# Half of the memory's value projection moved from ahead of the output projection to both sides of the last turn of the norm behind it

## The chip, the cores and the metric

One core of one Trainium2 chip runs the whole program. The time is device microseconds of one execution on that core; of three executions of the kernel before, the median is 1890.99 us (1888.59 to 1893.0).

## The reference, cut to what matters

The program is two transformer blocks of 512 tokens by 1024 channels in float32. In the first block a mixed convolution and dilated attention is followed by an output projection, then by cross attention to a memory of 256 tokens, then by a mixture of experts; the second block (forgetting attention, a state space layer, experts) comes behind it. The part that is touched:

```
x = x + mixed @ w_out[l]
h = rms_norm(x, xattn_norm_g[l])
m = rms_norm(mem, mem_norm_g[l])
x = x + memory_cross_attention(h, m, w_xq[l], w_xk[l], w_xv[l], w_xo[l])
```

The cross attention takes its queries from h (w_xq), and its keys and values from the memory m (w_xk, w_xv). Neither keys nor values depend on the output projection. The state space layer of the second block needs matrices (called H and G here) that depend on weights alone; GpSimd computes them during the first block.

## The kernel before

Each engine runs one instruction list, written out by hand in stages; semaphores order the engines against one another, and `end_stage` is a barrier of TensorE, ScalarE and VectorE. Nothing is scheduled by a planner. A matrix product of one tile is `accumulate` (line 261): for float32 eight products over the channels, 128 x 128 by 128 x 512, each of them two matmul instructions in the trace.

Weights of 2 MB (1024 rows by 512 columns of one matrix) come through a ring of four slots, in the order of the list `chunks`. SyncE issues the load of entry j as soon as entry j - 4 has been released (`w_used0`), in that order.

The stages around the change, on TensorE:

- `mem_pe`, the memory stage: 8 tiles of keys (w_xk), the turn of the convolution's part (`conv_mix_pe`), then 4 tiles of values (two column halves c of w_xv by two token tiles t), which ScalarE copies to `vx`; then the barrier.
- `resnorm_pe("r3", "n5", ...)`, the output projection and the norm n5 behind it. Column half b = 0 for four token tiles, then b = 1 for four token tiles. As soon as tile t has both halves, VectorE adds it to x (line 1476), ScalarE takes the sum of squares (line 1422), VectorE makes a variance of it (line 1495), GpSimd takes its power of -0.5 (line 1460), VectorE and ScalarE scale half a tile each (lines 1399 and 1394), and TensorE turns the tile (line 1381). `turn(t - 1)` stands inside tile t, behind its k = 5, so the turns of tiles 0 to 2 lie within the projection's own matmuls. `turn(3)` comes last, ahead of it `keep_busy(2, 2)`, four filling matmuls (line 268).
- `xattn_pe`: the queries, 8 tiles (w_xq), which need all four turned tiles; then the barrier, then the 16 steps of the cross attention. In every second step pair it also needs a G unit of GpSimd (`g_ready`), and in each fourth step the Hq loads that GpSimd issues (line 1154), for the matmuls of line 1174.

GpSimd's list in this stretch is `s5_matrices_pool`: it waits for VectorE's scalars (line 1060), then eight H units (lines 1104 to 1115, each ending in a DMA of its result), then the power for tile 0 of n5, a wait for the H units' DMAs and for all memory values, then eight G units (lines 1128 to 1148) with the powers for tiles 1 to 3 at the head of units 1 to 3, then the Hq loads:

```
resnorm_pool("n5", 0, 1)
for b in range(2):
    pool.wait_ge(S(f"h_out{b}"), 16 * 4)
pool.wait_ge(S("m4_sum"), since("m4_sum") + 12)
for u in range(8):
    Q, f0 = u // 2, 2 * (u % 2)
    if 1 <= u < T:
        resnorm_pool("n5", u, u + 1)
```

The G units write their intermediate results (`G_tmp`) over the memory's transpose `memT`, which the value projection reads; so they wait for it.

Of the kernel before, what the change touches and what calls it, by code (L numbers as in the profile page):

```python
# [8 lines left out]
P = 128  # L9
# [8 lines left out]
T = SEQ // P  # L18
KD = D // P
MEM = 256  # L20
MT = MEM // P
# [61 lines left out]
def shared_semaphores():  # L83

    shared = {}
    total = {}

    for tag, tiles in (("n1", 4), ("n4", 2), ("nm", 4), ("n5", 0), ("n6", 0), ("n7", 0), ("n9", 0)):
        names = (("sumsq", tiles), ("var", 1), ("rstd", 1), ("xn", tiles), ("turned", KD))
        if tag == "n1":  # L90
            names = (("sumsq", T), ("var", T), ("rstd", T), ("xn", T), ("turned", T))
        if tag == "n4":
            names = (("sumsq", MT), ("var", 1), ("rstd", 1), ("xn", MT), ("turned", 4))
        if tag == "nm":
            names = (("sumsq", 1), ("var", 1), ("rstd", 1), ("xn", T), ("turned", 2))
        if not tiles:
            names = (("sumsq", 2 * T), ("var", T), ("rstd", T), ("xn", T), ("turned", T))
        for what, n in names:
            shared[f"{tag}_{what}"] = (f"norm_{what}", total.get(what, 0))
            total[what] = total.get(what, 0) + n  # L100

    counts = {}
    for tag, n in (("n1", 0), ("a1", HEADS * T), ("n5", 0), ("x5", MEM_HEADS * T), ("n6", 0), ("n7", 0), ("f2", 8 * T), ("n9", 0)):
        if not n:
            for what, family, m in (("added", "masked", T if tag == "n7" else 2 * T), ("xa", "probs", T),
                                    ("hd", "pT", T), ("ha", "out", 1 if tag == "n7" else T)):
                if tag == "n1" and what in ("added", "xa"):
                    continue
                shared[f"{tag}_{what}"] = (f"attn_{family}", counts.get(family, 0))
                counts[family] = counts.get(family, 0) + m  # L110
            continue
        for what in ("scores", "masked", "probs", "turned", "pT", "rden", "pv", "out"):
            if tag == "x5" and what in ("masked", "rden"):
                continue
            shared[f"{tag}_{what}"] = (f"attn_{what}", counts.get(what, 0))
            if what in ("pv", "out"):
                counts[what] = counts.get(what, 0) + {"a1": HEADS // 2, "x5": KD, "f2": H2 // 2}[tag]
            else:
                counts[what] = counts.get(what, 0) + n
    shared["x5_norm"] = ("a1_norm", HEADS * T * 2 // 3)  # L120
    shared["x5_max"] = ("a1_sq", HEADS // 2)
    for t in range(T):
        shared[f"xback_{t}"] = (f"x_tile_{t}", 16)

    for family, tags in (("sum", (("g1", 24), ("m4", 12), ("r3", 8), ("q5", 8), ("r5", 8), ("u", 4), ("glu", 4),
                                  ("fox", 12), ("mx", 32), ("r8", 8))),
                         ("out", (("g1", 24), ("m4", 12), ("fox", 12)))):
        base = 0
        for tag, n in tags:
            shared[f"{tag}_{family}"] = (f"dense_{family}", base)  # L130
            base += n

    for what, n in (("gexp", 2), ("gshift", 1), ("hmid", 16 * T), ("logits", T), ("onehot", T), ("ranks", T + 1),
                    ("slots", 3), ("table", 2), ("xinit", 16 * T), ("egate", 1), ("gtab", 1), ("gslot", 1)):
        shared[f"{what}9"] = (f"{what}6", n)
    shared["wr9_in"] = ("wr6_in", 16)
    for g in range(NG):
        shared[f"yadd9_{g}"] = (f"yadd6_{g}", 16 * EG)
    for what, family, first, n in (("lt", "sp_exp", 3, T), ("lsum", "k_done", 4, T), ("rowtok", "sp_ang", 1, 1),
                                   ("planned", "sp_tab", 1, 1)):  # L140
        shared[f"{what}6"] = (family, first)
        shared[f"{what}9"] = (family, first + n)

    for what, n in (("up", NE), ("silu", NE), ("hready", NE), ("hturned", NE), ("hTready", NE), ("ysum", NE),
                    ("yready", NE), ("xturned", NE // 2), ("xready", NE // 2)):
        shared[f"{what}9"] = (f"{what}6", n)
    for q in range(4):
        shared[f"xg9_{q}"] = (f"xg6_{q}", 16 * NE // 2 // 4)
    for i in range(6):
        shared[f"w9_{i}"] = (f"w6_{i}", (16 if i % 2 else 32) * len(range(i // 2, NE, 3)))  # L150

    for slot in range(RING):
        shared[f"w_landed1_{slot}"] = (f"w_landed0_{slot}", 16 * 16 // RING)
    shared["w_used1"] = ("w_used0", 16)
    return shared
# [23 lines left out]
def build(nc, a, out):  # L179
    es = ExitStack()  # L180
    with es:
# [91 lines left out]
        def dense(name, w, c0, c1):  # L273
            chunks.append((name, w, c0, c1))

        w_in = a["w_in"][0]
        for c in range(6):
            dense(f"in{c}", w_in, 512 * c, min(512 * c + 512, IN1))
        for nm in ("w_xk", "w_xv", "w_out", "w_xq", "w_xo"):
            for c in range(2):  # L280
                dense(f"{nm}{c}", a[nm][0], 512 * c, 512 * c + 512)
        n_first = len(chunks)
        w2i = a["w_in_2"][0]
        dense("u", w2i, 1544, 2056)
# [621 lines left out]
        def mem_pe(pe):  # L906
            for c in range(2):
                arrived(pe, f"w_xk{c}")
                for i in range(4):
                    f = 4 * c + i  # L910
                    last = accumulate(ps[:, f, 0:MEM], [(weight(f"w_xk{c}")[:, k, i * P:i * P + P], memT[:, k, :])
                                                        for k in range(KD)])
                    last.then_inc(S("m4_sum"), 1)
                pe.wait_ge(S("m4_sum"), since("m4_sum") + 4 * (c + 1))
                pe.sem_inc(S("w_used0"), 1)
            conv_mix_pe(pe)
            for c in range(2):
                arrived(pe, f"w_xv{c}")
                for t in range(MT):
                    g = 8 + 2 * c + t  # L920
                    pe.wait_ge(S("m4_out"), since("m4_out") + g - 7)
                    last = accumulate(ps[:, g - 8, :], [(memT[:, k, t * P:t * P + P], weight(f"w_xv{c}")[:, k, :])
                                                        for k in range(KD)])
                    last.then_inc(S("m4_sum"), 1)
                pe.wait_ge(S("m4_sum"), since("m4_sum") + 8 + 2 * (c + 1))
                pe.sem_inc(S("w_used0"), 1)
            end_stage("pe", pe)

        def mem_act(act):
            s5_scalars_act(act)  # L930
            for g in range(12):
                act.wait_ge(S("m4_sum"), since("m4_sum") + g + 1)
                if g < 8:
                    nc.scalar.copy(kx[:, g, :], ps[:, g, 0:MEM]).then_inc(S("m4_out"), 1)
                    if g == 7:
                        conv_mix_act(act)
                else:
                    c, t = (g - 8) // 2, g % 2
                    nc.scalar.copy(vx[:, t, c * 512:c * 512 + 512], ps[:, g - 8, :]).then_inc(S("m4_out"), 1)
            end_stage("act", act)  # L940

        zeros = work[:, WORK - D:WORK]
# [120 lines left out]
        def s5_matrices_pool(pool):  # L1063
# [52 lines left out]
                               spare[:, 3072 + 1152 * (u % 2):4224 + 1152 * (u % 2)].rearrange("p (f n) -> p f n", f=2)  # L1116
                               ).then_inc(S(f"h_out{u % 2}"), 16)

            resnorm_pool("n5", 0, 1)
            for b in range(2):  # L1120
                pool.wait_ge(S(f"h_out{b}"), 16 * 4)
            pool.wait_ge(S("m4_sum"), since("m4_sum") + 12)
            for u in range(8):
                Q, f0 = u // 2, 2 * (u % 2)
                if 1 <= u < T:
                    resnorm_pool("n5", u, u + 1)
                if u < 4:
                    op(nc.gpsimd.memset(spare[:, 3072 + 1024 * u:4096 + 1024 * u], 0.0))
                if u == 4:
# [66 lines left out]
        def xattn_pe(pe):  # L1196
            pe.wait_ge(S("n5_hd"), since("n5_hd") + T)
            pe.wait_ge(S("n5_ha"), since("n5_ha") + T)
            for c in range(2):
                arrived(pe, f"w_xq{c}")  # L1200
                for i in range(4):
                    last = accumulate(ps[:, 4 * c + i, :], [(weight(f"w_xq{c}")[:, k, i * P:i * P + P], hT[:, k, :])
                                                            for k in range(KD)])
                    last.then_inc(S("q5_sum"), 1)
                pe.wait_ge(S("q5_sum"), since("q5_sum") + 4 * (c + 1))
                pe.sem_inc(S("w_used0"), 1)
# [109 lines left out]
        def resnorm_pe(r, n, src, names, part, m=None):  # L1316
# [48 lines left out]
                pe.sem_inc(S(f"w_used{part}"), 1)  # L1365
            if m:
                logits(2)
            turn(3)
            if m:
                lsum(2)  # L1370
                logits(3)
                lsum(3)
# [41 lines left out]
        def resnorm_act(r, n, gain, m=None):  # L1414
# [31 lines left out]
                        act.dma_start(acc(m)[t * P:t * P + P, :], x[:, t, :]).then_inc(S(f"xinit{m}"), 16)  # L1446
            if m:
                keep_logits(2)
            turned_act(n, 3, gain)
            if m:  # L1450
                keep_logits(3)
                act.wait_ge(S(f"gshift{m}"), since(f"gshift{m}") + 1)
# [1571 lines left out]
```

## Time and profile before

| what | us |
|---|---|
| median of three runs | 1890.99 |
| the profiled execution: its span | 1891.0 |
| TensorE busy (matmuls) | 1656.6 (88%) |
| GpSimd busy | 407.8 (22%) |
| VectorE busy | 504.4 (27%) |
| ScalarE busy | 329.6 (17%) |

The span runs from the first to the last instruction of one profiled execution; it equals the runs' median, so nothing lies around it that would have to be added. The names PE, DVE, ACT, POOL and SP in the profile are TensorE, VectorE, ScalarE, GpSimd and SyncE. A row of a timeline gives the start, the duration, the line of the kernel, the operation with its operands, and in brackets how long the engine stood idle ahead of it and what released it.

### The profile page before, as it was taken

How to read it: one execution, taken by the hardware profiler on the slowest of the kernel's cores; microseconds unless marked ns; L12 is line 12 of the kernel's file. 1: busy time of each engine (PE TensorE's matmuls, PEld its weight loads, DVE VectorE, ACT ScalarE, POOL GpSimd, SP SyncE). 2: the span in 40 equal slices, each digit the busy share in tenths (PEclk: the TensorE clock that was granted, in tenths of full speed). 3: DMA queues.
4: the chain of work that ended last, by engine and by line, in shares of the span. 5: the costliest groups of instructions: out<-in, count | busy, mean ns of one | idle time of the engine just before them, and what ended most of it. 6: DMA issues, size and time to landing. Idle time of an engine off the chain costs nothing.

```text
span 1891.0 us, 18404 instructions
## 1 busy us (share of the span) xinstructions
PE 1656.6 (88%) x6984; PEld 789.9 (42%) x6984; DVE 504.4 (27%) x1201; ACT 329.6 (17%) x704; POOL 407.8 (22%) x411
## 2 busy tenths in 40 slices
PE   8999889999898987877777779999899998998775
PEld 4445446444544332222222235544444444554432
DVE  4665766020324211000000021614300015311110
ACT  3002551021311000000000030313400013111111
POOL 0122543982201111111111110015201001122222
PEclk9999999999997998999998989999999998999898
DMA  8122004512646999999999755941031246999993
GB/s 314 47 89 101 11 1 151 197 64 98 218 185 246 376 414 419 417 419 416 419 420 416 309 182 135 257 112 45 1 89 56 78 190 247 377 397 399 403 404 123
DMA packets 101717, 436.94 MB, mean 231 GB/s; under 512 B 15656, under 2 KB 23496, under 8 KB 75392
## 3 DMA queue, kind: packets, MB, share of 16 engines
q1 hardware_dynamic: 58896, 299.03, 41.9%
q10 hardware_dynamic: 24272, 105.99, 13.7%
q0 software_dynamic: 18464, 30.76, 5.9%
q8 instruction: 57, 0.93, 0.2%
q14 instruction: 28, 0.23, 0.0%
HBM read 414.19 MB, written 40.91 MB: 241 GB/s over the span
## 4 chain that ended last, share of the span: by engine, by line
PE 52%; DMA 28%; DVE 7%; POOL 4%; issue 3%; ACT 3%; PEldq 0%; SPq 0%; ACTq 0%; PEld 0%; POOLq 0%; DVEq 0%
PE ps L261 26%; DMA ring<-in_w 17%; PE ps L1771 9%; DMA kept<-in_w_expert_up 5%; PE ps L1355 4%; DMA work<-hmid,rowtok 3%; PE ps L1787 2%; DMA ring<-in_w_expert_up 2%; PE ps L2262 2%; PE ps L779 1%; PE ps L764 1%; PE ps L738 1%; PE ps L1762 1%; PE ps L483 1%; POOL ring L1112 1%
## 5 line engine op out<-in xcount | busy, mean ns | idle before, releaser
L1771 PE MATMUL ps<-ring,work 128*64 128x256 f32 (+1 forms) x1472 | 274.1, 530 | 59.4 <-DMA ring<-in_w 36.4
L261 PE MATMUL ps<-kept,ring 128*128 128x512 f32 x640 | 277.8, 593 | 3.0 <-ACT kept L524 1.4
L1771 PEld LDWEIGHTS ps<-ring,work 128*64 128x64 f32 x1472 | 116.4, 150 | 220.4 <-issue 127.9
L1890 DVE TENSOR_TENSOR work<-work,ps 128x256 f32<-128x256 f32 (+1 forms) x64 | 22.7, 355 | 613.5 <-ACT work L1849 581.6
L261 PEld LDWEIGHTS ps<-kept,ring 128*128 128x128 f32 x640 | 121.0, 190 | 154.9 <-issue 151.8
L1787 PE MATMUL ps<-ring,work 128*64 128x512 f32 x544 | 129.6, 611 | 27.2 <-issue 26.2
L1937 POOL DMA_INDIRECT hres<-work,rowdst x33 | 51.7, 1567 | 434.5 <-ACT work L1859 434.2
L1771 PE MATMUL ps<-kept,work 128*64 128x512 f32 (+1 forms) x640 | 116.2, 519 | 32.6 <-DMA kept<-in_w 22.2
L261 PE MATMUL ps<-ring,kept 128*128 128x512 f32 (+1 forms) x320 | 125.0, 550 | 0.3 <-PE ps L261 0.3
L1355 PE MATMUL ps<-ring,kept 128*128 128x512 f32 x256 | 112.9, 595 | 1.7 <-ACTq L245 1.4
L1849 ACT ACTIVATE work<-ps 128x256 f32<-128x256 f32 (+1 forms) x64 | 21.1, 330 | 447.2 <-PE ps L1771 447.2
L1937 POOL DMA_INDIRECT out<-work,rowdst x33 | 51.9, 1574 | 187.4 <-ACT work L1859 186.2
L1771 PEld LDWEIGHTS ps<-kept,work 128*64 128x64 f32 x640 | 48.3, 145 | 102.6 <-issue 50.5
L1859 ACT ACTIVATE work<-ps,gslot 128x512 f32<-128x512 f32 x64 | 44.0, 687 | 249.8 <-PE ps L1787 249.8
L261 PEld LDWEIGHTS ps<-ring,kept 128*128 128x128 f32 x320 | 60.4, 190 | 62.4 <-issue 60.4
L1787 PEld LDWEIGHTS ps<-ring,work 128*64 128x64 f32 x544 | 40.3, 139 | 84.1 <-issue 82.5
L1355 PEld LDWEIGHTS ps<-ring,kept 128*128 128x128 f32 x256 | 47.5, 190 | 59.8 <-issue 56.8
L1787 PE MATMUL ps<-kept,work 128*64 128x512 f32 x240 | 57.3, 612 | 11.2 <-issue 11.2
L1355 PE MATMUL ps<-ring,work 128*128 128x512 f32 x128 | 56.9, 596 | 2.4 <-POOL work L2810 2.2
L261 PE MATMUL ps<-ring 128*128 128x512 f32 x128 | 55.3, 592 | 0.0
L621 DVE SCALAR_TENSOR_TENSOR ring<-ring,cols 128x512 f32<-128x512 f32 x60 | 54.4, 949 | 0.6
L2803 DVE TENSOR_TENSOR work<-work,ps 128x512 f32<-128x512 f32 x16 | 11.0, 689 | 149.3 <-PE ps L261 149.3
(459 smaller groups left out, 1905.6 us busy)
## 6 DMA issues: line engine op xcount, KB each, us to landing
ring<-in_w SPq DMA_DIRECT2D x46, 2048.0 KB
kept<-in_w SPq DMA_DIRECT2D x21, 2048.0 KB, 8.1
ring<-in_w ACTq DMA_DIRECT2D x20, 2048.0 KB
ring<-in_w_in SPq DMA_DIRECT2D x13, 2048.0 KB, 14.6
ring<-in_w_expert_gate SPq DMA_DIRECT2D x24, 1024.0 KB, 24.0
ring<-in_w_expert_up SPq DMA_DIRECT2D x24, 1024.0 KB, 32.1
kept<-in_w ACTq DMA_DIRECT2D x9, 2048.0 KB, 26.3
ring<-in_w_expert_down ACTq DMA_DIRECT2D x18, 1024.0 KB, 33.4
```

Source lines behind the costliest of these rows:

```text
L261: last = nc.tensor.matmul(out_, l, r, start=i == 0, stop=i == len(pairs) - 1)
L483: nc.tensor.matmul(ps[:, 6 + f % 2, :], perm, raw(f), start=True, stop=True).then_inc(S("swapped"), 1)
L621: ins = dve.scalar_tensor_tensor(cacc[:, c, :], cpad[:, c, j:j + SEQ], w, cacc[:, c, :], ALU.mult, ALU.add)
L738: nc.tensor.matmul(ps[:, (i + m) % 4, :], q1[r, h // 2, t * P:t * P + P], k1[r, h // 2, :], start=True, stop=True).then_inc(S("a1_scores"), 1)
L1355: last = nc.tensor.matmul(ps[:, b * T + t, :], src(k)[:, t * P:t * P + P], weight(nm)[:, k, :], start=k == 0, stop=k == KD - 1)
L1771: last = nc.tensor.matmul(ps[64 * hf:64 * hf + 64, bank, 0:ff].rearrange("p (w n) -> p w n", w=2), xT[:, k, :], up[:, :, k * ff + hf * hw: ...
L1787: last = nc.tensor.matmul(ps[64 * hf:64 * hf + 64, bank, :], hT_[:, i % nch, 64 * (i // nch):64 * (i // nch) + 64], down[:, i, hf * 512:hf ...
L1849: nc.scalar.activation(gb[:, i % 2, 0:hw], ps[:, i % 2, 0:hw], ACT.Silu).then_inc(S(f"silu{m}"), 1)
L1859: nc.scalar.activation(yb[:, j % 4, :], ps[:, 6 + j % 2, :], ACT.Identity, scale=gslot[:, expert(j):expert(j) + 1]).then_inc(S(f"yready{m} ...
L1890: dve.tensor_tensor(hb[:, i % 2, 0:hw], gb[:, i % 2, 0:hw], ps[:, i % 2, hw:ff], ALU.mult).then_inc(S(f"hready{m}"), 1)
L1937: return pool.indirect_dma_start(out=by_half(acc(m)), out_offset=bass.IndirectOffsetOnAxis(ap=rows_, axis=0), in_=src, in_offset=None, bou ...
L2262: last = nc.tensor.matmul(ps[64 * q:64 * q + 64, s2, :], hs[:, k, 2 * s2 + q, :], weight("u")[:, k, :], start=k == 0, stop=k == KD - 1)
```

## The change

In the memory stage TensorE now computes only the first column half of the values. The second half's two tiles are put into `resnorm_pe` for r3, one on each side of `turn(3)`: tile 0 behind the last matmul of the output projection and ahead of `keep_busy(2, 2)` and the turn, tile 1 behind the turn. They go to the PSUM banks 4 and 5, and ScalarE copies them out on both sides of its own part of the last turn. The order of the weight ring changes with it: both halves of w_out come ahead of the second half of w_xv. On GpSimd all four powers of n5 come ahead of the G units, and the G units wait for the late values. The queries' second column half waits for the two late copies.

```diff
--- before.py
+++ after.py
@@ -122,9 +122,9 @@
     for t in range(T):
         shared[f"xback_{t}"] = (f"x_tile_{t}", 16)
 
-    for family, tags in (("sum", (("g1", 24), ("m4", 12), ("r3", 8), ("q5", 8), ("r5", 8), ("u", 4), ("glu", 4),
+    for family, tags in (("sum", (("g1", 24), ("m4", 10), ("r3", 8), ("q5", 8), ("r5", 8), ("u", 4), ("glu", 4),
                                   ("fox", 12), ("mx", 32), ("r8", 8))),
-                         ("out", (("g1", 24), ("m4", 12), ("fox", 12)))):
+                         ("out", (("g1", 24), ("m4", 10), ("fox", 12)))):
         base = 0
         for tag, n in tags:
             shared[f"{tag}_{family}"] = (f"dense_{family}", base)
@@ -276,9 +276,9 @@
         w_in = a["w_in"][0]
         for c in range(6):
             dense(f"in{c}", w_in, 512 * c, min(512 * c + 512, IN1))
-        for nm in ("w_xk", "w_xv", "w_out", "w_xq", "w_xo"):
-            for c in range(2):
-                dense(f"{nm}{c}", a[nm][0], 512 * c, 512 * c + 512)
+        for nm, c in (("w_xk", 0), ("w_xk", 1), ("w_xv", 0), ("w_out", 0), ("w_out", 1), ("w_xv", 1),
+                      ("w_xq", 0), ("w_xq", 1), ("w_xo", 0), ("w_xo", 1)):
+            dense(f"{nm}{c}", a[nm][0], 512 * c, 512 * c + 512)
         n_first = len(chunks)
         w2i = a["w_in_2"][0]
         dense("u", w2i, 1544, 2056)
@@ -914,29 +914,41 @@
                 pe.wait_ge(S("m4_sum"), since("m4_sum") + 4 * (c + 1))
                 pe.sem_inc(S("w_used0"), 1)
             conv_mix_pe(pe)
-            for c in range(2):
-                arrived(pe, f"w_xv{c}")
-                for t in range(MT):
-                    g = 8 + 2 * c + t
-                    pe.wait_ge(S("m4_out"), since("m4_out") + g - 7)
-                    last = accumulate(ps[:, g - 8, :], [(memT[:, k, t * P:t * P + P], weight(f"w_xv{c}")[:, k, :])
-                                                        for k in range(KD)])
-                    last.then_inc(S("m4_sum"), 1)
-                pe.wait_ge(S("m4_sum"), since("m4_sum") + 8 + 2 * (c + 1))
+            arrived(pe, "w_xv0")
+            for t in range(MT):
+                pe.wait_ge(S("m4_out"), since("m4_out") + t + 1)
+                memory_values(t, 0, t).then_inc(S("m4_sum"), 1)
+            pe.wait_ge(S("m4_sum"), since("m4_sum") + 10)
+            pe.sem_inc(S("w_used0"), 1)
+            end_stage("pe", pe)
+
+        def memory_values(bank, c, t):
+
+            return accumulate(ps[:, bank, :], [(memT[:, k, t * P:t * P + P], weight(f"w_xv{c}")[:, k, :])
+                                               for k in range(KD)])
+
+        def later_values_pe(pe, t):
+            if t == 0:
+                arrived(pe, "w_xv1")
+            pe.wait_ge(S("n5_added"), since("n5_added") + T + t + 1)
+            memory_values(4 + t, 1, t).then_inc(S("late_values"), 1)
+            if t:
+                pe.wait_ge(S("late_values"), 2)
                 pe.sem_inc(S("w_used0"), 1)
-            end_stage("pe", pe)
+
+        def keep_late_values(act, t):
+            act.wait_ge(S("late_values"), t + 1)
+            nc.scalar.copy(vx[:, t, 512:1024], ps[:, 4 + t, :]).then_inc(S("late_kept"), 1)
 
         def mem_act(act):
             s5_scalars_act(act)
-            for g in range(12):
+            for g in range(8):
                 act.wait_ge(S("m4_sum"), since("m4_sum") + g + 1)
-                if g < 8:
-                    nc.scalar.copy(kx[:, g, :], ps[:, g, 0:MEM]).then_inc(S("m4_out"), 1)
-                    if g == 7:
-                        conv_mix_act(act)
-                else:
-                    c, t = (g - 8) // 2, g % 2
-                    nc.scalar.copy(vx[:, t, c * 512:c * 512 + 512], ps[:, g - 8, :]).then_inc(S("m4_out"), 1)
+                nc.scalar.copy(kx[:, g, :], ps[:, g, 0:MEM]).then_inc(S("m4_out"), 1)
+            conv_mix_act(act)
+            for t in range(MT):
+                act.wait_ge(S("m4_sum"), since("m4_sum") + 9 + t)
+                nc.scalar.copy(vx[:, t, 0:512], ps[:, t, :]).then_inc(S("m4_out"), 1)
             end_stage("act", act)
 
         zeros = work[:, WORK - D:WORK]
@@ -1116,14 +1128,12 @@
                                spare[:, 3072 + 1152 * (u % 2):4224 + 1152 * (u % 2)].rearrange("p (f n) -> p f n", f=2)
                                ).then_inc(S(f"h_out{u % 2}"), 16)
 
-            resnorm_pool("n5", 0, 1)
+            resnorm_pool("n5")
             for b in range(2):
                 pool.wait_ge(S(f"h_out{b}"), 16 * 4)
-            pool.wait_ge(S("m4_sum"), since("m4_sum") + 12)
+            pool.wait_ge(S("late_values"), MT)
             for u in range(8):
                 Q, f0 = u // 2, 2 * (u % 2)
-                if 1 <= u < T:
-                    resnorm_pool("n5", u, u + 1)
                 if u < 4:
                     op(nc.gpsimd.memset(spare[:, 3072 + 1024 * u:4096 + 1024 * u], 0.0))
                 if u == 4:
@@ -1198,6 +1208,8 @@
             pe.wait_ge(S("n5_ha"), since("n5_ha") + T)
             for c in range(2):
                 arrived(pe, f"w_xq{c}")
+                if c:
+                    pe.wait_ge(S("late_kept"), MT)
                 for i in range(4):
                     last = accumulate(ps[:, 4 * c + i, :], [(weight(f"w_xq{c}")[:, k, i * P:i * P + P], hT[:, k, :])
                                                             for k in range(KD)])
@@ -1365,7 +1377,11 @@
                 pe.sem_inc(S(f"w_used{part}"), 1)
             if m:
                 logits(2)
+            if r == "r3":
+                later_values_pe(pe, 0)
             turn(3)
+            if r == "r3":
+                later_values_pe(pe, 1)
             if m:
                 lsum(2)
                 logits(3)
@@ -1446,7 +1462,11 @@
                         act.dma_start(acc(m)[t * P:t * P + P, :], x[:, t, :]).then_inc(S(f"xinit{m}"), 16)
             if m:
                 keep_logits(2)
+            if r == "r3":
+                keep_late_values(act, 0)
             turned_act(n, 3, gain)
+            if r == "r3":
+                keep_late_values(act, 1)
             if m:
                 keep_logits(3)
                 act.wait_ge(S(f"gshift{m}"), since(f"gshift{m}") + 1)
```

## Rows read from the trace of the kernel before

**Rows 1.** The profile's page: span, and the chain that ended last by engine.

```profile
span 1891.0 us, 18404 instructions
...
PE 52%; DMA 28%; DVE 7%; POOL 4%; issue 3%; ACT 3%; PEldq 0%; SPq 0%; ACTq 0%; PEld 0%; POOLq 0%; DVEq 0%
```

**Rows 2.** The chain that ended last in order of time: start us, us, what.

```profile
316.51 0.61 POOL ring L1085
...
401.83 0.69 POOL ring L1146
```

**Rows 3.** Timeline of PE: start us, us, engine, line, operation, [idle before, releaser].

```profile
312.93 13.90 PE L261 MATMUL ps<-ring,work 128*128 128x512 f32 x32
...
341.82 27.73 PE L1355 MATMUL ps<-ring,kept 128*128 128x512 f32 x64 [0.71 <-ACTq L245]
...
381.79 1.04 PE L1381 MATMUL ps<-ident,kept 128*128 128x128 f32 x8
...
398.51 1.88 PE L1355 MATMUL ps<-ring,kept 128*128 128x512 f32 x4
400.70 1.95 PE L268 MATMUL ps<-ident 128*128 128x512 f32 x4 [0.30 <-PE ps L1355]
404.48 1.09 PE L1381 MATMUL ps<-ident,kept 128*128 128x128 f32 x8 [1.82 <-DVE kept L1399]
406.85 13.54 PE L261 MATMUL ps<-kept,ring 128*128 128x512 f32 x31 [1.28 <-DVE kept L1410]
```

**Rows 4.** Timeline of POOL (GpSimd), H units, powers and first G units.

```profile
328.51 0.80 POOL L1115 DMA_DIRECT2D ssm_h<-ring  x1 [0.30 <-POOL ring L1113]
...
377.68 0.75 POOL L1115 DMA_DIRECT2D ssm_h<-ring  x1 [0.30 <-POOL ring L1113]
378.77 0.58 POOL L1460 TENSOR_TENSOR st<-st,halves 128x1 f32<-128x1 f32 x1 [0.34 <-DVE st L1495]
381.42 0.95 POOL L1128 MEMSET ring<- 128x1024 f32 x1 [2.07 <-issue]
```

**Rows 5.** Timelines of DVE, then of ACT, around two of norm n5's tiles.

```profile
378.46 0.21 DVE L1495 TENSOR_SCALAR st<-st 128x1 f32<-128x1 f32 x1 [0.79 <-ACT junk L1422]
...
403.28 1.14 DVE L1399 TENSOR_SCALAR kept<-kept,st 128x512 f32<-128x512 f32 x1 [1.09 <-POOL st L1460]
...
379.38 0.72 ACT L1394 ACTIVATE kept<-kept,st 128x512 f32<-128x512 f32 x1 [0.95 <-POOL st L1460]
```

**Rows 6.** Timeline of ACT, the copy of the first half's last tile.

```profile
326.87 0.58 ACT L939 COPY work<-ps 128x512 f32<-128x512 f32 x1 [6.28 <-PE ps L261]
```

**Rows 7.** Timeline of the SP queue: waits of the weight loads end here.

```profile
297.53 14.57 SPq L335 DMA_DIRECT2D ring<-in_w_out  x2
...
462.53 53.79 SPq L1952 DMA_DIRECT2D ring<-in_w  x4
543.13 34.96 SPq L1957 DMA_DIRECT2D ring<-in_w  x2
```

**Rows 8.** Windows: stretch, busy us of each engine, PEclk, DMA share, GB/s.

```profile
809.00:811.00 2.00, 2.00 (x6) 0.73 (x8) 0.00 (x0) 0.00 (x0) 0.00 (x0) 0.50 1.04 440
...
815.00:817.00 2.00, 2.00 (x12) 0.58 (x10) 0.00 (x0) 0.00 (x0) 0.00 (x0) 1.00 1.02 388
```

**Rows 9.** Timeline of PE, bursts of 32 expert matmuls.

```profile
791.06 7.07 PE L1771 MATMUL ps<-ring,work 128*64 128x512 f32 x32
...
808.96 9.94 PE L1771 MATMUL ps<-kept,work 128*64 128x512 f32 x32 [5.87 <-DMA kept<-in_w]
...
840.59 7.09 PE L1771 MATMUL ps<-ring,work 128*64 128x512 f32 x32 [3.48 <-DMA ring<-in_w]
```

**Rows 10.** Timeline of POOL, first Hq loads behind the last G unit.

```profile
436.19 1.58 POOL L1154 DMA_DIRECT2D work<-ssm_h  x2 [0.59 <-POOL kept L1146]
```

**Rows 11.** One line's instructions (line 1154): issue to landing.

```profile
DMA to landing us min/median/max: 4.3/5.1/8.8
```

**Rows 12.** Timeline of PE, first use of the Hq loads.

```profile
471.28 1.09 PE L1174 MATMUL ps<-work,ring 128*32 128x256 f32 x16
```

## The prediction

> **What bounds the kernel now.** I read the page first: one core, a span of 1891.0 us, and a chain of which 52% is TensorE, 28% DMA, only 4% GpSimd [rows 1]. An average of that kind doesn't tell what one stage is worth, so I next read the chain in order of time around the change. There the reader is to see that from 316.51 to past 401.83 us, beside the whole output projection, the chain is not on TensorE: it runs through GpSimd, lines 1085 to 1146 [rows 2], goes on to GpSimd's power for norm n5 (line 1460), which released VectorE's scaling of tile 3 at 403.28 [rows 5], and only with that comes back to TensorE, at 404.48. Third, TensorE's timeline: first half of the value projection 312.93 to 326.83, the second up to 0.71 us ahead of 341.82, output projection 341.82 to 400.39, with the turn of tile 0 at 381.79, then idle 1.82 us before the turn of tile 3 and 1.28 us before the queries, which start at 406.85 [rows 3]. So TensorE waits here for 3.10 us only, and it is the wait that the change means to fill.
>
> Fourth, and decisive, GpSimd's own timeline [rows 4]. It is one queue, in program order. The eight H units (lines 1104 to 1115) end one every 7.02 us: the first issue on line 1115 is at 328.51, the eighth at 377.68, so (377.68 - 328.51) / 7. Behind the eighth stands the power for tile 0 of norm n5. It started at 378.77, and it was released by VectorE's line 1495, which started at 378.46 [rows 4, 5]. GpSimd was free at 377.68 + 0.75 = 378.43. So the norm of tile 0 and the end of the H units come within 0.3 us of one another today: GpSimd is free just in time. From power to turn takes 378.77 to 379.38 (power, and the start of ScalarE behind it), 0.72 (ScalarE's half, the longer here) [rows 5], and about 0.06 to TensorE (tile 3's last half ended at 403.28 + 1.14 = 404.42, its turn began at 404.48 [rows 3, 5]): ready at 380.16, 1.6 us before TensorE came to it at 381.79.
>
> **The change, part by part.**
>
> *The half that leaves the memory stage.* Its two tiles go, and the stage ends behind the first half: 312.93 + 13.90 = 326.83. ScalarE's copy of the last tile (0.58 us, at 326.87 [rows 6]) and the hand-over of the stage (0.71 us [rows 3]) stay. The output projection starts at 327.54 instead of 341.82, 14.28 us earlier. Its weights don't hold it: with the new order w_out0 is one place earlier in the ring and w_out1 takes the place that w_out0 had, whose load was issued at 297.53 [rows 7], 58 us before it is needed.
>
> *What that wins on TensorE.* All steps to the turn of tile 0 move by the same 14.28 us: TensorE comes to it at 381.79 - 14.28 = 367.51. But the H units don't move. They stand behind VectorE's scalars, on which GpSimd's line 1085 starts at 316.51 [rows 2], and nothing in the change touches these; the units still end at 378.43. The power for tile 0 can start at about 378.53 (0.1 us for the release), and by the path above the turn is ready at 378.53 + 1.39 = 379.92. TensorE then stands for 379.92 - 367.51 = 12.4 us in the middle of the output projection. Of the 14.28 us, 381.79 - 379.92 = 1.87 are left. The later powers no longer wait behind G units, but tiles 1 and 2 were turned without any idle time before, so nothing comes of it.
>
> *The clock behind that stand.* The trace of before has no stand of that length whose price can be read; the nearest rows are TensorE's waits for expert weights. After an idle 5.87 us the next 32 matmuls took 9.94 us, against 7.07 us for the same 32 without a gap; the granted clock was 0.50 behind that gap, the lower level of 1.2 GHz, and 1.00 from 815 us on, some 6 us later [rows 8, 9]. After an idle 3.48 us they took 7.09. So the cost of a 12.4 us stand lies between 0 and 2.87 us as far as these rows reach; I take the 2.87 of the longest gap, to which the stand is nearest. The Trainium skill ("TensorE: Matmul & The Clock Gate", Part 1) says that the ramp penalty is under 1% of a typical span and should not be fitted to a count of cold matmuls. By that advice the term is dropped and the sum is 1900.2 instead of 1903.1; the row at 808.96 has a price for it, so I keep it.
>
> *The rest of the output projection.* From the turn of tile 0 to the last matmul: 381.79 to 398.51 + 1.88 = 400.39, so 18.60 us [rows 3]. It now ends at 379.92 + 18.60 + 2.87 = 401.39.
>
> *The half that is added.* In TensorE's order it does not lie beside the wait but around it: tile 0 of it ahead of tile 3's turn, with the four filling matmuls of line 268 still behind it, tile 1 after the turn. Each is 16 matmuls of the form that took 13.90 us for 32, so 6.95 us. From the last matmul to the queries: 0.30 (hand-over) + 6.95 + 1.95 (line 268) + 1.09 (turn) + 6.95 + 0.30 (wait for its own sum) = 17.54 us [rows 3]. Before it was 406.85 - 400.39 = 6.46. The 3.10 us of idle time vanish under this, but 13.9 us of matmuls went in. The queries start at 401.39 + 17.54 = 418.93.
>
> *Sum.* 418.93 - 406.85 = **12.1 us later**; as terms: -1.87 (left of the move) + 2.87 (clock) + 11.08 (17.54 - 6.46).
>
> *ScalarE's two late copies* (0.58 us each) stand behind tile 2's turn and behind tile 3's. The first is done while TensorE runs line 268 and the turn; the second while the queries' first half runs (27.7 us for 64 matmuls of this form [rows 3]), long before its banks 4 and 5 are wanted. Cost nothing; without that cover 0.6 us.
>
> *GpSimd's G units* now wait for the late values (they write over the memory's transpose), 418.63 instead of 381.42. Before they ran from 381.42 to 436.19 - 0.59 = 435.60 [rows 4, 10], with three powers of n5 among them, 0.58 us each by the row of tile 0's [rows 4], 1.7 us together; without these 52.5 us. They end at 471.1, and the pair of Hq loads follows at 471.7 (0.59 us later, as before), the second one issued about 0.8 us after the first [rows 10]. Loads of line 1154 took 4.3 to 8.8 us to land [rows 11]: 476.0 for the first at best, 481.3 for the second at worst. The first matmuls that need them (line 1174) are at 471.28 + 12.08 = 483.36 [rows 12]. Before, the margin was over 25 us; it is now 2 to 7. Hidden, so nothing, but this is what is late next.
>
> *SyncE's loads.* w_xo1 now waits for the late half: issued at 418.6, wanted when w_xo0 is done with, 543.13 before [rows 7], over 100 us later. The expert loads start on the queries' end (462.53 before [rows 7]) and on later events of the cross attention, all of which move by the same 12.1 us. So I see nothing behind the change that takes the loss up again.
>
> **The rivals.** The forecast is the sum: 1891.0 + 12.1 = 1903.1 us. The profiled span equals the runs' median (1890.99), so nothing has to be shifted.
>
> *A. The clock costs nothing* (as after the 3.48 us gap): 1903.1 - 2.87 = 1900.2. For it: one row of its kind. Against: the stand is twice as long as the gap of 5.87 us, which did cost [rows 9].
>
> *B. The G units end too late.* If a Hq load takes longer than about 11 us from its issue, or the G units start some 2 us after their release (such an "issue" gap of 2.07 us stands ahead of the first one today [rows 4], there covered by the wait for the H loads), the cross attention waits for GpSimd: 1 to 3 us more, 1905. It decides from a landing at 483.4 on.
>
> *C. Not slower: nothing holds tile 0.* If GpSimd had its power for tile 0 done by 366 us, the output projection would run through: last matmul at 400.39 - 14.28 = 386.11, queries at 386.11 + 17.54 = 403.65, 3.2 us earlier, 1887.8, which is within the 0.2% (3.8 us) that a measurement of this kernel can tell from no change. This is the change doing what its words say. For it: the idle 3.10 us are there. Against: the eight H units would have to end 12 us sooner, or the power be issued among them, and neither is in the diff.
>
> *D. The loss is taken up by the expert stage*, where DMA is the bound: about 1891 to 1896. Against: its loads start on TensorE's events, which all move.
>
> **How the numbers follow.** Forecast 0.70, A 0.12, B 0.10, C 0.05, D 0.03. Range: from A less 2 us of measurement, 1898, to B's upper end, 1906. Faster by over 0.2%: 0.02 (C with more won than I count). Within 0.2%: 0.05 (the rest of C, most of D). Slower: 0.93.
>
> **What would show it.** Right: TensorE idle for some 12 us ahead of line 1381's first turn, released by ScalarE or VectorE, these by GpSimd's power right behind the last H unit at about 378.5; a granted clock of 0.5 for some microseconds behind it; the queries' first matmul at about 419; G units from about 419 to 471; first Hq loads landing ahead of line 1174. Wrong: H units that end earlier than 378, a turn of tile 0 near 368, or an idle time ahead of the first line 1174 that is put down to a DMA.

## The result: slower by half a per cent

| kernel | median us | runs | ratio to before, 95% interval |
|---|---|---|---|
| before | 1892.36 | 20 | |
| changed | 1902.95 | 20 | 1.0051 [1.0040, 1.0062] |

By the ratio the change costs 9.7 us of 1892.36, with an interval from 7.6 to 11.7. The prediction said 12.1.

The profiled execution of the changed kernel has a span of 1899.3 us, that of before 1891.0. These two spans are not what the change costs: single executions of the kernel before lie between 1886 and 1904 us, and the changed kernel's profile reached the memory stage 5.5 us earlier (its first value matmul is at 307.42, before it was 312.93 [rows 3]). So I compare one stretch inside each profile: **from the first matmul of the values to the first matmul of the queries**. Before it is 406.85 - 312.93 = 93.92 us [rows 3], changed 412.48 - 307.42 = 105.06: 11.14 us more.

TensorE's timeline of the changed kernel, to be read beside [rows 3] (the output projection is line 1367 now and the turns are line 1397):

```profile
307.42 13.90 PE L261 MATMUL ps<-ring,work 128*128 128x512 f32 x32
322.03 27.73 PE L1367 MATMUL ps<-ring,kept 128*128 128x512 f32 x64 [0.71 <-ACTq L245]
349.91 12.25 PE L1367 MATMUL ps<-ring,kept 128*128 128x512 f32 x28
374.48 1.94 PE L1397 MATMUL ps<-ident,kept 128*128 128x128 f32 x8 [12.31 <-ACT kept L1410]
376.21 8.76 PE L1367 MATMUL ps<-ring,kept 128*128 128x512 f32 x16
...
393.42 1.88 PE L1367 MATMUL ps<-ring,kept 128*128 128x512 f32 x4
395.61 7.11 PE L261 MATMUL ps<-ring,work 128*128 128x512 f32 x16 [0.30 <-PE ps L1367]
402.55 1.88 PE L268 MATMUL ps<-ident 128*128 128x512 f32 x4
404.26 1.04 PE L1397 MATMUL ps<-ident,kept 128*128 128x128 f32 x8
405.14 7.03 PE L261 MATMUL ps<-ring,work 128*128 128x512 f32 x16
412.48 17.83 PE L261 MATMUL ps<-kept,ring 128*128 128x512 f32 x41 [0.30 <-PE ps L261]
```

The output projection does begin 14.6 us behind the values' first matmul instead of 28.9. But ahead of the first turn, inside the projection, TensorE stands for 12.31 us, and the turn's eight transposes take 1.94 us where they took 1.04. Then the two added tiles (16 matmuls each) stand around the last turn, with no idle time ahead of it.

GpSimd's timeline of the same execution (line 1127 is the H units' DMA, line 1480 the power, line 1138 the first G unit), and behind it VectorE's row for the variance of tile 0 (line 1515):

```profile
372.18 0.75 POOL L1127 DMA_DIRECT2D ssm_h<-ring  x1 [0.30 <-POOL ring L1125]
373.00 0.58 POOL L1480 TENSOR_TENSOR st<-st,halves 128x1 f32<-128x1 f32 x1
...
412.32 0.95 POOL L1138 MEMSET ring<- 128x1024 f32 x1 [14.60 <-PE ps L261]
```

```profile
358.67 0.21 DVE L1515 TENSOR_SCALAR st<-st 128x1 f32<-128x1 f32 x1 [0.79 <-ACT junk L1438]
```

The last H issue ends at 372.18 + 0.75 = 372.93 and the power for tile 0 starts 0.07 us later. Nothing released it, there is no idle time to show: its variance had been there since 358.67 + 0.21 = 358.88, 14 us earlier, and it was simply next in the queue. In [rows 4] it had waited 0.34 us for VectorE. The G units start 14.60 us behind the last power, released by TensorE's late values.

The chain that ended last, in order of time around the stand (start us, us, what):

```profile
371.13 0.76 POOL ring L1125
...
372.18 0.75 POOL ssm_h L1127
...
373.00 0.59 POOL st L1480
...
373.61 0.73 ACT kept L1410
...
374.48 1.94 PE ps L1397 x8
```

GpSimd's H unit, its DMA issue, its power, ScalarE's scaling, TensorE's turn, one behind the other with at most 0.3 us between two of them. This chain is the stand.

Windows across the stand (busy us and count of PE, PEld, DVE, ACT, POOL, then granted clock, DMA share, GB/s):

```profile
367.00:369.00 2.00, 0.00 (x0) 0.00 (x0) 0.00 (x0) 0.00 (x0) 1.92 (x4) 0.50 0.50 189
...
377.00:379.00 2.00, 2.00 (x4) 0.90 (x3) 0.15 (x1) 0.60 (x3) 0.00 (x0) 0.50 0.02 4
379.00:381.00 2.00, 2.00 (x5) 0.77 (x5) 0.75 (x1) 0.36 (x1) 0.00 (x0) 0.83 0.00 0
381.00:383.00 2.00, 2.00 (x6) 0.90 (x5) 0.70 (x2) 1.07 (x3) 0.56 (x1) 1.00 0.00 0
```

From 367 to 369 us TensorE has no matmul, and the granted clock is already 0.50, the lower level of 1.2 GHz. It is still 0.50 in the window 377 to 379, in which TensorE is busy throughout, and 1.00 from 381 us on.

### The profile page after: what moved, and what is told of

It reads as the page before. It is cut to its first block, busy times and chain, and to the rows that moved or that the text cites. A ratio compares the mean times of both kernels' runs of the same rounds, so it can differ in the third digit from the quotient of the medians.

```text
span 1899.3 us, 18405 instructions
## 1 busy us (share of the span) xinstructions
PE 1650.6 (87%) x6984; PEld 785.9 (41%) x6984; DVE 502.0 (26%) x1201; ACT 329.6 (17%) x704; POOL 407.6 (21%) x411
## 4 chain that ended last, share of the span: by engine, by line
PE 54%; DMA 27%; DVE 7%; POOL 4%; issue 3%; ACT 3%; SPq 1%; PEldq 0%; ACTq 0%; PEld 0%; DVEq 0%; POOLq 0%
PE ps L261 27%; DMA ring<-in_w 17%; PE ps L1791 9%; PE ps L1367 5%; DMA ring<-in_w_expert_up 4%; DMA kept<-in_w_expert_up 2%; PE ps L1807 2%; DMA work<-hmid,rowtok 2%; PE ps L2282 2%; PE ps L779 1%; PE ps L764 1%; SPq L1972 1%; PE ps L1782 1%; PE ps L738 1%; POOL ring L1124 1%
## 6 DMA issues: line engine op xcount, KB each, us to landing
ring<-in_w_in SPq DMA_DIRECT2D x13, 2048.0 KB, 14.6
```

## The experiments

One theory stood against several rivals. **Theory:** the power for tile 0 is stuck behind the eight H units in GpSimd's queue. **Rivals:** the turn is held by something else that the change did (the new order of the weight ring, the new order of GpSimd's powers as such, late G units), or the slow clock costs nothing. Each ratio below is to the kernel before as it ran beside that experiment: median 1892.77 us for GpSimd's order alone and for the second run without the filler, 1890.85 us for the others.

**Both powers early.** The changed kernel, with two of the four powers put among the H units:

```diff
                                ).then_inc(S(f"h_out{u % 2}"), 16)
+                if u in (5, 6):
+                    resnorm_pool("n5", u - 5, u - 4)
 
-            resnorm_pool("n5")
+            resnorm_pool("n5", 2)
```

> The changed kernel, but GpSimd issues the power for tile 0 of n5 behind the sixth H unit and that for tile 1 behind the seventh, the other two behind the eighth. Measured from the first matmul of the values' first half to the first matmul of the queries: 93.92 us before, 105.06 us changed. Theory (the power is stuck behind the H units): no idle time ahead of the first turn, the clock stays at 1.0, and the stretch falls to 90.7 us (105.06 less 12.3 of stand and 2.2 of slow clock): 14 us less than the changed kernel and 3.2 us less than before, time about 1889 where before is 1892. Rival (what holds the turn is something else, the new order of the weight ring or ScalarE's and VectorE's own queues): the stand of 12.3 us stays whatever GpSimd's order is, and the time is that of the changed kernel, 1902.

Measured: the stretch is 402.55 - 312.55 = 90.00 us, as the theory said (90.7). The time is 1889.53 us, ratio 0.9993 [0.9978, 1.0007], where the changed kernel had 1.0051. Against before it is too close to call: the stretch is 3.9 us shorter, which is within the interval, near its edge. TensorE's timeline of this run:

```profile
312.55 13.90 PE L261 MATMUL ps<-ring,work 128*128 128x512 f32 x32
...
355.04 12.26 PE L1369 MATMUL ps<-ring,kept 128*128 128x512 f32 x28
367.13 1.04 PE L1399 MATMUL ps<-ident,kept 128*128 128x128 f32 x8
...
383.49 1.88 PE L1369 MATMUL ps<-ring,kept 128*128 128x512 f32 x4
...
402.55 22.98 PE L261 MATMUL ps<-kept,ring 128*128 128x512 f32 x53 [0.30 <-PE ps L261]
```

and GpSimd's, around the first power (line 1482):

```profile
361.57 0.75 POOL L1127 DMA_DIRECT2D ssm_h<-ring  x1 [0.30 <-POOL ring L1125]
364.11 0.58 POOL L1482 TENSOR_TENSOR st<-st,halves 128x1 f32<-128x1 f32 x1 [1.79 <-DVE st L1517]
```

There is no idle time ahead of the turn at 367.13 any more. The power for tile 0 now waits 1.79 us for its variance, and the H unit behind it is late by that, which harms nobody. Nothing in the weight ring or on the other engines was touched, so the rival is out. (This profile is one of those in which GpSimd is 1.7 us further along, see the last section; the two runs without the filler, below, have the same queue without that lead, and no stand either.)

**One power early, by one H unit.** A dose between the two:

```diff
+                if u == 6:
+                    resnorm_pool("n5", 0, 1)
 
-            resnorm_pool("n5")
+            resnorm_pool("n5", 1)
```

> The changed kernel with only the power for tile 0 moved, and only ahead of the last H unit (7.0 us earlier), the others as they are. Theory: the stand ahead of the first turn shrinks from 12.3 to 5.3 us; but the power for tile 1 now stands behind the last H unit, which ends at the time at which the power for tile 0 started in the changed kernel, so turn 1 is ready some 1.5 us behind that, when TensorE has come about 7 us further: no second stand. The stretch falls by 7 us to about 98, or to 97 if a stand of 5.3 us costs less of the clock. Rival (the stand is not GpSimd's): 105, as in the changed kernel.

```profile
309.31 13.90 PE L261 MATMUL ps<-ring,work 128*128 128x512 f32 x32
...
367.80 1.66 PE L1399 MATMUL ps<-ident,kept 128*128 128x128 f32 x8 [3.74 <-DVE kept L1417]
...
404.95 20.41 PE L261 MATMUL ps<-kept,ring 128*128 128x512 f32 x47 [0.30 <-PE ps L261]
```

Measured: a stand of 3.74 us where 5.3 were expected, and a stretch of 404.95 - 309.31 = 95.64 us instead of 97 to 98. The direction is the theory's: with one H unit less ahead of the power the stand is 8.57 us shorter. Some 1.7 us of that are the start of this execution (last section), the remaining 6.9 us are about one H unit, 7.02 us. Time 1893.89 us, ratio 1.0020 [1.0008, 1.0033].

**The stand filled.** The changed kernel, with 26 matmuls of line 268 ahead of the first turn:

```diff
+                if t == 0 and n == "n5":
+                    pe.wait_ge(S("n5_added"), since("n5_added") + T)
+                    keep_busy(2, 13)
```

> The changed kernel with 26 filling matmuls (11.3 us) ahead of the first turn of n5, into a bank that nobody reads; otherwise as it is. Theory: GpSimd's power comes when it came, so the turn starts at the same place (67.1 us behind the first matmul of the values), but the granted clock stays at 1.0 through the stand and behind it; the rest of the projection takes 18.6 instead of 20.8 us and the stretch falls from 105.1 to 102.8. Rival (the slow clock costs nothing, the 20.8 us have another cause): the rest stays at 20.8 us. The time differs by about 2 us, less than one run's spread; the trace decides.

```profile
315.17 13.90 PE L261 MATMUL ps<-ring,work 128*128 128x512 f32 x32
...
369.76 11.32 PE L268 MATMUL ps<-ident 128*128 128x512 f32 x26
380.92 1.04 PE L1400 MATMUL ps<-ident,kept 128*128 128x128 f32 x8
...
397.27 1.88 PE L1370 MATMUL ps<-ring,kept 128*128 128x512 f32 x4
...
416.33 9.25 PE L261 MATMUL ps<-kept,ring 128*128 128x512 f32 x21 [0.30 <-PE ps L261]
```

Windows of this run, over the filling matmuls and behind them:

```profile
369.00:381.00 12.00, 12.00 (x30) 5.26 (x29) 0.49 (x1) 0.72 (x1) 9.70 (x14) 1.00 0.25 97
381.00:400.00 19.00, 18.70 (x63) 9.43 (x62) 5.73 (x10) 6.34 (x19) 1.11 (x2) 1.00 0.01 2
```

Measured: from the first turn to the last matmul of the projection 397.27 + 1.88 - 380.92 = 18.23 us, against 393.42 + 1.88 - 374.48 = 20.82 in the changed kernel; the turn takes 1.04 us again, and the granted clock is 1.00 in both windows. So the stand costs 2.6 us of slow clock besides its own length. The stretch is 416.33 - 315.17 = 101.16, less than the 102.8 expected: the turn came 65.75 us behind the first value matmul, not 67.1. Most of that is again the start of this execution (last section). The filling matmuls, not the power, set the turn's place here: it follows them without idle time, while GpSimd's power, at 379.08, would have let it begin at about 380.6 (the changed kernel's 374.48 - 373.00 = 1.48 us from power to turn). Time 1899.58 us, ratio 1.0042 [1.0025, 1.0058]; as expected, the time alone could not have shown it.

**GpSimd's order alone.** The kernel before, with only its powers put together:

```diff
-            resnorm_pool("n5", 0, 1)
+            resnorm_pool("n5")
 ...
-                if 1 <= u < T:
-                    resnorm_pool("n5", u, u + 1)
```

> The kernel before, with only GpSimd's part of the change: the four powers of n5 stand together behind the H units, the G units behind them (and, as before, behind the values, which are long done). Nothing moves on TensorE. Theory (the H units are the holder; behind them only tile 3's power was late, by the end of a G unit): no stand at the first turn, the last turn some 0.4 to 0.8 us earlier, the stretch from the first value matmul to the first query matmul 93.1 to 93.5 us where it was 93.92; the G units start some 21 us later and stay hidden; the time the same within 0.2%. Rival (the change's loss comes from the powers' new order, or from G units that start late): a stretch of 100 us or more, or a wait ahead of the matmuls that use the Hq loads, and a time 0.3 to 0.6% above before.

```profile
313.04 13.90 PE L261 MATMUL ps<-ring,work 128*128 128x512 f32 x32
...
403.82 1.09 PE L1379 MATMUL ps<-ident,kept 128*128 128x128 f32 x8 [1.40 <-DVE kept L1397]
406.19 19.12 PE L261 MATMUL ps<-kept,ring 128*128 128x512 f32 x44 [1.28 <-DVE kept L1408]
```

Measured: 406.19 - 313.04 = 93.15 us, 0.77 less than before; the last turn waited 1.40 us instead of 1.82. Time 1893.05 us, ratio 0.9998 [0.9981, 1.0015]. The order of the powers is no part of the loss, and neither is a start of the G units that is 21 us later: the Hq loads behind them were issued at 455.36, before at 436.19 [rows 10], and nothing waited for them. In the changed kernel the G units start 36 us later than before, counted from the first value matmul; its own trace answers for that (next section).

**Both powers early, no filler.** The first experiment, and without the four matmuls of line 268 ahead of this stage's last turn:

```diff
-                if t == 3:
+                if t == 3 and m:
                     keep_busy(2, 2)
```

> As the kernel with both powers early, and without the four filling matmuls ahead of the last turn of n5, which have nothing to fill any more when a tile of values stands there. Theory: these four lie on TensorE's path, so the stretch falls by another 1.7 to 1.95 us to about 88.9, 5 us less than before; time about 1887 where before is 1892. Rival (the last turn still waits for its norm behind the tile of values, so that the filler is covered): no difference to the kernel with the filler.

> The kernel with both powers early and no filler once more, in five more rounds, to see whether its gain holds: by the stretch (88.28 us against 93.92) 5.6 us, 0.3%. If its first profiled execution fell on a good start and the gain is not there, the time is that of before within 0.1%.

TensorE's timeline of the second of these two runs:

```profile
310.18 13.90 PE L261 MATMUL ps<-ring,work 128*128 128x512 f32 x32
...
364.76 1.04 PE L1399 MATMUL ps<-ident,kept 128*128 128x128 f32 x8
...
381.12 1.88 PE L1369 MATMUL ps<-ring,kept 128*128 128x512 f32 x4
383.31 7.10 PE L261 MATMUL ps<-ring,work 128*128 128x512 f32 x16 [0.30 <-PE ps L1369]
390.25 1.04 PE L1399 MATMUL ps<-ident,kept 128*128 128x128 f32 x8
...
398.46 26.85 PE L261 MATMUL ps<-kept,ring 128*128 128x512 f32 x62 [0.30 <-PE ps L261]
```

Measured: a stretch of 398.46 - 310.18 = 88.28 us, the same in both runs, 5.64 less than before and 1.72 less than with the filler, so the rival is out: no idle time stands ahead of the last turn at 390.25. The times are 1886.16 us, ratio 0.9971 [0.9957, 0.9985], and 1885.95 us, ratio 0.9966 [0.9952, 0.9981]. Both intervals lie below 1: with its norm not held and without the filler, the move makes the kernel 0.3% faster than before.

## Why the prediction was right, step by step

**The place and the holder** were right. The stand is ahead of the first turn, 12.31 us by the profile where 12.4 were predicted, and it ends through GpSimd's power behind the eighth H unit. With the powers for tiles 0 and 1 put earlier, and nothing else, it was gone; with the one for tile 0 earlier by one H unit, it shrank by about that unit.

**What is left of the move**: -1.87 us predicted. The first turn came 374.48 - 307.42 = 67.06 us behind the first value matmul, before 68.86 [rows 3]: -1.80.

**The clock**: +2.87 us predicted from one gap in the expert stage. Measured, the run from first turn to last matmul took 20.82 us instead of 18.60: +2.22. Rival A, a stand that costs nothing of the clock, is out: with the stand filled the same run took 18.23. The term was somewhat too large against 18.60, but nearer than that looks: the 18.60 of before themselves held some waiting. With the powers no longer behind G units the run takes 18.24 us (first experiment, and the same with GpSimd's order alone). So the slow clock costs 2.6, and 0.36 came back. The step "tiles 1 and 2 were turned without any idle time before, so nothing comes of it" is the one that was not quite right: before, VectorE's scaling of tile 1 ran from 388.64 to 389.79, behind a power that had waited for the first G unit, and TensorE's turn of tile 1 began at 389.84, some 0.3 us later than its own matmuls would have let it; merged rows of the timeline list no gap there. Two things made that scaling late, the power and its own length: it took 1.15 us beside GpSimd's G unit, in the changed kernel, with GpSimd idle, 0.49. The Trainium skill ("TensorE: Matmul & The Clock Gate", Part 1) puts the ramp penalty under 1% of a typical span and advises against fitting it to a count of cold matmuls. The trace agrees with the size, 2.6 us of 1899.3, which is 0.14%; but that is a quarter of the loss, so the measurement decides for keeping the term.

That the term came so near is partly luck. The prediction read two gaps of the expert stage, and the price there doesn't grow with the gap's length: in the same trace 32 such matmuls took 10.09 us, 3.0 more than without a gap, behind an idle time of only 2.83 us, less than the 3.48 us that cost nothing [rows 9]:

```profile
726.75 10.09 PE L1771 MATMUL ps<-ring,work 128*64 128x512 f32 x32 [2.83 <-DMA ring<-in_w]
```

The rows gave a spread of about 0 to 3 us and no rule for a stand of 12 us; the 2.6 measured lies within it.

**The added half**: 17.54 us predicted from last matmul to queries, measured 412.48 - 395.30 = 17.18. Row by row it is the 0.30, 6.94, 1.71, 0.88, 7.34 us between the starts in the timeline; the prediction had added durations, and neighbours overlap by about 0.2 us. Against 6.46 before: +10.72, predicted +11.08.

Together -1.80 + 2.22 + 10.72 = 11.14 us in the profile, against 12.08 predicted. The runs' 9.7 [7.6, 11.7] lie a little below both; the interval holds the 11.14 but not the 12.08. One possible reason stands in the last section. That the changed kernel's 1902.95 us meet the 1903.1 of the forecast almost exactly is luck: beside it the kernel before took 1892.36 us and not 1890.99, and the loss was 2.4 us smaller than forecast. Nor is a profiled span the time of a run: in every run that lists both, the time is 1.8 to 2.3 us above the span, so the agreement of 1891.0 with the median of before was chance. The forecast is unharmed by that, since its base is the median too.

**What was hidden stayed hidden.** The G units ended late, and the pair of Hq loads was issued at

```profile
465.02 1.57 POOL L1164 DMA_DIRECT2D work<-ssm_h  x2 [0.59 <-POOL kept L1156]
```

with its first use at

```profile
477.07 1.09 PE L1184 MATMUL ps<-work,ring 128*32 128x256 f32 x16
```

and landings of

```profile
DMA to landing us min/median/max: 4.3/5.4/8.8
```

The second load of the pair, issued about 0.8 us behind the first, lands at the latest at 465.8 + 8.8 = 474.6, 2.4 us ahead of its use. No idle time stands ahead of that first use, so rival B (late G units) did not come about, but its margin is as thin as predicted (2 to 7 us). Rival C, the move doing what its words say, is what the first experiment made of it: 90.00 us in the stretch, 3.9 less than before where 3.2 were forecast; the 0.7 more are the 0.36 of waiting that came back and the 0.36 by which the added half was counted too long. Rival D, the expert stage taking up the loss (a loss of at most 5 us), is out by the interval of 7.6 to 11.7.

## What to carry to other kernels

Work that is moved ahead in time brings forward only the engine it stands on. Before counting the gain, look at what every other engine's queue is doing at the new time of each hand-over: here a 0.58 us instruction stood behind 56 us of unrelated work in GpSimd's queue, and was in time only because TensorE used to be late. And where work is moved into a wait, the filler that covered the wait should go with it: left in, these four matmuls cost 1.7 us.

## What the runs showed that was not expected

In some executions the granted clock falls to its lower level as the memory stage begins, although the keys, with which it begins, were not changed. In the run with the stand filled, the first half of the keys (64 matmuls) took 15.77 us, the second 14.05; in the kernel before, whose row stands behind, the first half took 14.08:

```profile
283.89 15.77 PE L261 MATMUL ps<-work,ring 128*128 128x256 f32 x64 [0.52 <-DVEq L245]
299.80 14.05 PE L261 MATMUL ps<-work,ring 128*128 128x256 f32 x64
```

```profile
283.33 14.08 PE L261 MATMUL ps<-work,ring 128*128 128x256 f32 x64 [0.53 <-DVEq L245]
```

Windows of the run with the stand filled:

```profile
284.00:286.00 2.00, 2.00 (x7) 1.71 (x8) 0.96 (x2) 0.08 (x1) 2.00 (x3) 0.72 0.00 0
286.00:288.00 2.00, 2.00 (x6) 1.53 (x6) 2.00 (x1) 0.00 (x0) 2.00 (x2) 0.50 0.73 262
288.00:290.00 2.00, 2.00 (x11) 1.70 (x10) 1.82 (x7) 0.40 (x3) 0.47 (x1) 0.93 0.00 0
```

The granted clock there was 0.50 between 286 and 288 us, with TensorE busy throughout; why it falls in some executions and not in others, no run here shows. From the first key matmul to the first value matmul the profiled executions took either 29.60 us (before, changed, GpSimd's order alone, both runs without the filler) or 31.28 (both powers early, one power early, the stand filled). GpSimd's H units don't wait for TensorE, so in an execution of the second kind they are 1.69 us further along when TensorE comes to the first turn. That accounts for most of the stand of 3.74 us instead of 5.3 in the second experiment (5.3 - 1.69 = 3.6) and of the early turn in the third (67.06 - 1.69 = 65.37, and the filling matmuls held it to 65.75). As an estimate from these numbers, the changed kernel would lose 11.14 - 1.69 = 9.45 us in the stretch in such an execution, which would bring the runs' 9.7 nearer; how many of its 20 runs were of that kind no profile shows, so that part stays open.
